# Output projection of a two-layer trunk: six of eight pairs of row blocks by seven half-size products

## What was changed

The first two pairs of the output projection stay as they are; the other six go through `seven`. The operand sums (three for each of eight block pairs) are made on VectorE between the residual rows of the plain pairs and lie where the mixers' outputs were; the difference that the seventh product needs (`xo3`) is made in place after the last plain row. The weight sums lie in the feed-forward's usual place. Residual rows have six buffers instead of four and are added by pairs in `residual_pair`. ScalarE stores the two rows of a pair as soon as both are added, and scales and squares them around the copies of the next pair; the last two rows are scaled and squared half by half and stored after that. The two halves of the sum over squares are multiplied after the second and third row of the up projection rather than after the first, and the reciprocal root is taken half by half. The semaphores for the row buffers, not shown, follow their new number.

```diff
@@ -175,7 +175,7 @@
     SIG2 = [x.rearrange("p (x t) -> p x t", x=2) for x in SIGP]
     ACC2 = fv(ACO, 2 * T).rearrange("p (x t) -> p x t", x=2)
     S0G = fv(ACO + 6 * T + 514, 512)
-    XR = [fv(STO, T), fv(STO + T, T), ACC[0], ACC[1]]
+    XR = [fv(STO, T), fv(STO + T, T), ACC[0], ACC[1], ACC[2], ACC[3]]
 
     HBO = B0
     HB = [fv(HBO, 1144), fv(HBO + 1144, 1144)]
...
@@ -257,6 +257,9 @@
     FXO = ([SWO + 2112 + 256 * i for i in range(4)] + [o_ + 1096 + 256 * i for i in range(4)]
            + [SQO + 256 * i for i in range(14)] + [EPO + 256 * i for i in (21, 32)])
     PLAIN = 6
+    OPLAIN = 2
+    OXO = [MIXO + 2240 + 256 * i for i in range(9)] + [MIXO + 5088 + 256 * i for i in range(15)]
+    U2O, U3O = fv(SWO + 1536, 512), fv(SWO + 2048, 512)
     TURN = ("D", 0, 1, 7)
 
     def raw(w):
...
@@ -266,7 +269,7 @@
 
     def depth(w):
 
-        return 8 if w[0] in ("P", "U") else 11
+        return 8 if w[0] in ("P", "U", "O") else 11
 
     def blocks(w):
 
...
@@ -298,6 +301,8 @@
 
         if w[0] == "U":
             return ("U", w[1], w[2] - 1) if w[2] not in (PLAIN, 22) else ("D", w[1], 0, 7) if w[2] == 22 else None
+        if w[0] == "O" and w[3] == OPLAIN:
+            return None
         if w[0] == "D" and w[3] == 0:
             return ("U", w[1], 22 * w[2] + 21)
         return before(w)
...
@@ -313,6 +318,10 @@
     def fx(i, k):
 
         return bv(FXO[8 * i + k], 512)
+
+    def ox(i, k):
+
+        return bv(OXO[8 * i + k], 512)
 
     def xrow(k):
         return XG[:, k, PRE:PRE + T]
...
@@ -578,6 +590,8 @@
                     pc = qslot("C", w, bank=banks[2])
                     if late == 1:
                         e.wait_ge(s.dve_done, at["ex", w[1]])
+                    if late == 5:
+                        e.wait_ge(s.dve_done, at["ox", w[1]])
                     e.wait_ge(s.dve_done, at["s1", w])
                     product("m5", pc, lambda k: summed(w, 1)[:, k, :], t1, fresh=True)
                     return pc
...
@@ -612,8 +626,8 @@
                     p6()
                     p2()
                 e.wait_ge(s.act_done, at["u2", w])
-                if late in (1, 3):
-                    e.wait_ge(s.dve_done, at["xd" if late == 1 else "xf3", w[1]])
+                if late in (1, 3, 5):
+                    e.wait_ge(s.dve_done, at[{1: "xd", 3: "xf3", 5: "xo3"}[late], w[1]])
                 product("m7", pa, lambda k: summed(w, 3)[:, k, :], t3)
                 if late != 2:
                     ends(0)
...
@@ -695,12 +709,33 @@
                 rest(("wo", l, m), 0, 16, lambda k: raw(w)[:, m, k, :], lambda k, a, b: mg(k)[:, a:b],
                      ready_g if m == 0 else None)
             at["wuse", w] = P.n
-            for m in range(2, 16):
+            def out_seven(p):
+
+                w = ("O", l, 0, p)
+                v = raw(w)
+                b = 4 * (p % 2)
+
+                def ends(x):
+                    t = PQ[b + 3] if x else qslot("h", w, bank=b + 3)
+                    for k in range(16):
+                        i = e.matmul(t[:, 81 * x:81 * x + 81], v[:, x, k, :], mg(k)[:, 1024:T], start=k == 0,
+                                     stop=k == 15)
+                    if x:
+                        P.done(i, "h", w)
+
+                seven(w, (b + 1, b, b + 2), lambda k: mg(k)[:, 0:512], lambda k: mg(8 + k)[:, 0:512],
+                      lambda k: mg(8 + k)[:, 512:1024], lambda k: ox(0, k), lambda k: ox(1, k),
+                      lambda k: mg(k)[:, 512:1024], lambda k: ox(2, k), ends, late=5 if p == OPLAIN else 0)
+                at["wuse", w] = P.n
+
+            for m in range(2, 2 * OPLAIN):
                 w = ("O", l, 0, m // 2)
                 landed(w)
                 first(("wo", l, m), 0, 16, lambda k: raw(w)[:, m % 2, k, :], lambda k, a, b: mg(k)[:, a:b])
                 rest(("wo", l, m), 0, 16, lambda k: raw(w)[:, m % 2, k, :], lambda k, a, b: mg(k)[:, a:b])
                 at["wuse", w] = P.n
+            for p in range(OPLAIN, 8):
+                out_seven(p)
 
             st = "f%d" % l
 
...
@@ -718,8 +753,10 @@
                     if g % 2 == 0:
                         landed(w)
                     first(("up", l, g), 0, 16, lambda k: raw(w)[:, g % 2, k, :], xg, ready if g == gs[0] else None)
-                    if g == 0:
-                        norm_sums(st, 0)
+                    if g == 1:
+                        norm_sums(st, 0, "q")
+                    if g == 2:
+                        norm_sums(st, 0, "p")
                 for g in gs:
                     w = ("U", l, g // 2)
                     rest(("up", l, g), 0, 16, lambda k: raw(w)[:, g % 2, k, :], xg, ready if g == gs[0] else None)
...
@@ -1119,19 +1156,62 @@
                 e.wait_ge(s.dve_done, at["c12", w])
                 A.done(act(out=sg2[:, :, 512:1024], in_=sg2[:, :, 512:1024], func=AF.Sigmoid), "sg2", l, j)
             fst = "f%d" % l
-            for m in range(16):
-                b_ = m % 4
+
+            def gained(m, ph):
+                a, b = (0, 512) if ph == "q" else (512, T)
+                e.wait_ge(s.dve_done, at["x1", l, m, ph])
+                g = PRM[:, O_NF + 16 * l + m:O_NF + 16 * l + m + 1]
+                A.done(act(out=XG[:, m, PRE + a:PRE + b], in_=XR[m % 6][:, a:b], func=AF.Copy, scale=g),
+                       "xg", fst, ph, m)
+
+            def squared(m, ph):
+                a, b = (0, 512) if ph == "q" else (512, T)
+                if m >= 3:
+                    e.wait_ge(s.dve_done, at["ssadd", fst, ph, m - 2])
+                dst = SIG[m % 2][:, a:b] if m else ss(fst, a, b)
+                A.done(act(out=dst, in_=XR[m % 6][:, a:b], func=AF.Square), "sq", fst, ph, m)
+
+            def stored(m):
+                XS[m % 6].by([e.dma_start(out=x1_d[m], in_=XR[m % 6])], "xs", l, m)
+
+            def row_out(m):
                 for ph in "qp":
-                    a, b = (0, 512) if ph == "q" else (512, T)
-                    e.wait_ge(s.dve_done, at["x1", l, m, ph])
-                    g = PRM[:, O_NF + 16 * l + m:O_NF + 16 * l + m + 1]
-                    A.done(act(out=XG[:, m, PRE + a:PRE + b], in_=XR[b_][:, a:b], func=AF.Copy, scale=g),
-                           "xg", fst, ph, m)
-                    if m >= 3:
-                        e.wait_ge(s.dve_done, at["ssadd", fst, ph, m - 2])
-                    dst = SIG[m % 2][:, a:b] if m else ss(fst, a, b)
-                    A.done(act(out=dst, in_=XR[b_][:, a:b], func=AF.Square), "sq", fst, ph, m)
-                XS[b_].by([e.dma_start(out=x1_d[m], in_=XR[b_])], "xs", l, m)
+                    gained(m, ph)
+                    squared(m, ph)
+
+            def row_kept(m):
+                e.wait_ge(s.dve_done, at["x1", l, m, "p"])
+                stored(m)
+
+            for m in range(2 * OPLAIN - 2):
+                row_out(m)
+                row_kept(m)
+            for p in range(OPLAIN, 8):
+                w = ("O", l, 0, p)
+                if p == OPLAIN:
+                    row_out(2 * p - 2)
+                    row_kept(2 * p - 2)
+                    first_copy(w)
+                    row_kept(2 * p - 1)
+                else:
+                    row_kept(2 * p - 2)
+                    row_kept(2 * p - 1)
+                    first_copy(w)
+                    row_out(2 * p - 2)
+                e.wait_ge(s.pe_done, at["m6", w])
+                if p > OPLAIN:
+                    e.wait_ge(s.dve_done, at["u23", ("O", l, 0, p - 1)])
+                A.done(act(out=U2O, in_=pq("A", w), func=AF.Copy), "u2", w)
+                row_out(2 * p - 1)
+                e.wait_ge(s.pe_done, at["m7", w])
+                A.done(act(out=U3O, in_=pq("A", w), func=AF.Copy), "u3", w)
+            for ph in "qp":
+                for m in (14, 15):
+                    gained(m, ph)
+                for m in (14, 15):
+                    squared(m, ph)
+            for m in (14, 15):
+                stored(m)
             at["xs_end", l] = tuple(x.n for x in XS)
 
             def history(u):
...
@@ -1747,11 +1828,11 @@
             def residual(m):
                 for ph, a, b_, src in lin("wo", m, 0):
                     if ph == "q":
-                        e.wait_ge(s.xr_landed[m % 4], at["xr", l, m])
-                    tt(XR[m % 4][:, a:b_], src, XR[m % 4][:, a:b_], ADD, "x1", l, m, ph)
-
-            def squares(m, sq):
-                for ph in "qp":
+                        e.wait_ge(s.xr_landed[m % 6], at["xr", l, m])
+                    tt(XR[m % 6][:, a:b_], src, XR[m % 6][:, a:b_], ADD, "x1", l, m, ph)
+
+            def squares(m, sq, halves="qp"):
+                for ph in halves:
                     a, b_ = (0, 512) if ph == "q" else (512, T)
                     e.wait_ge(s.act_done, at["sq", fst, ph, m])
                     own()
...
@@ -1759,11 +1840,65 @@
                     tt(d, d, sq[:, a:b_], ADD, "ssadd", fst, ph, m)
                     at["ss", fst, ph] = D.n
 
```

(90 more changed lines are left out.)

## The computation

```python
for l in range(DEPTH):                       # DEPTH = 2, D_MODEL = 2048
    xn = rmsnorm(x, norm_mix[l])
    ...
    merged = g[:, :, 0] * br_a + g[:, :, 1] * br_b + g[:, :, 2] * br_c + g[:, :, 3] * br_d
    x = x + merged @ w_o[l]
    h, st = causal_dwconv(rmsnorm(x, norm_ffn[l]) @ ffn_up[l], past_ffn[l], ffn_dw[l])
    h_g, h_v = jnp.split(h, 2, axis=-1)
    x = x + (jax.nn.silu(h_g) * h_v) @ ffn_down[l]
y = rmsnorm(x, norm_final)
```

## Baseline

| what | value |
| --- | --- |
| median of three runs | 3827.17 us |
| profiled execution: time, span of the slowest core | 3826.91 us, 3825.4 us |
| spans of the 8 cores | 3812.4 to 3825.4 us, granted clock 0.993 to 0.994 |
| busy: TensorE, VectorE, ScalarE | 97%, 66%, 33% |
| output projection of layer 0, 886.3 to 1001.8 us: TensorE, VectorE, ScalarE busy | 115.5, 43.9, 41.5 us |
| the same stretch: granted clock, DMA share | 1.00, 0.81 |
| copy of 128x512 out of PSUM by ScalarE, mean | 0.60 us |
| adding 128x512 out of PSUM by VectorE, mean | 0.70 us |
| row store from issue to landing, row load, in that stretch (medians) | 10.3 us, 9.0 us |

### Profiler output for the unedited kernel

One profiled execution on the slowest core, in us unless ns is written; L12 is line 12 of the kernel. 1 busy time (PEld: TensorE's weight loads), 2 busy tenths in 40 slices (PEclk: granted clock), 3 DMA queues, 4 the chain that ended last, 5 costly groups with the idle time before them and its releaser, 6 DMA issues.

```text
span 3825.4 us, 64444 instructions; the slowest of 8 cores (3812.4 to 3825.4 us)
## 1 busy us (share of the span) xinstructions
PE 3711.0 (97%) x23953; PEld 1849.8 (48%) x23953; DVE 2531.6 (66%) x3167; ACT 1244.9 (33%) x2091; POOL 148.5 (4%) x279
## 2 busy tenths in 40 slices
PE   6999999999999999999999999999999999999998
PEld 3444455544444445544444444455444444445545
DVE  4888744454588846886569895554437886478835
ACT  3212322223355403554321223222233552055503
POOL 0000000000000000000000000000000000000000
PEclk9999999999999999999999999999999999999999
DMA  9435154446644485445773233434484446754464
GB/s 226 82 59 85 30 98 72 83 75 186 133 82 83 105 196 130 83 81 128 188 161 73 57 62 69 83 72 81 94 217 90 81 79 142 188 99 89 77 165 129
DMA packets 89183, 412.56 MB, mean 108 GB/s; under 512 B 9904, under 2 KB 25520, under 8 KB 62512
## 3 DMA queue, kind: packets, MB, share of 16 engines
q0 software_dynamic: 40624, 272.91, 40.2%
q1 hardware_dynamic: 27936, 83.66, 6.9%
q10 hardware_dynamic: 20320, 51.87, 3.6%
HBM read 620.38 MB, written 60.91 MB: 178 GB/s over the span
## 4 chain that ended last, share of the span: by engine, by line
PE 75%; DVE 13%; issue 6%; DMA 4%; ACT 1%; SPq 1%; DVEq 0%; ACTq 0%
PE PS L569 40%; PE PS L383 10%; PE PS L374 10%; DVE AR L1343 8%; DVE AR L1340 5%; PE PS L667 2%; PE PS L661 2%; DMA AR<-sa 2%; PE PS L384 2%; PE PS L831 2%; PE PS L637 1%; PE PS L737 1%; DMA oc<-AR 1%; PE PS L759 1%; PE PS L475 1%
## 5 line engine op out<-in xcount | busy, mean ns | idle before, releaser
L569 PE MATMUL PS<-AR 128*128 128x512 bf16 x8715 | 1921.2, 379 | 36.6 <-DVE AR L1340 30.9
L569 PEld LDWEIGHTS PS<-AR 128*128 128x128 bf16 x8715 | 840.4, 98 | 1041.0 <-issue 59.5
L1340 DVE TENSOR_TENSOR AR<-AR 128x512 bf16<-128x512 bf16 (+13 forms) x1261 | 1014.0, 827 | 330.2 <-ACT AR L1099 204.7
L1340 DVE TENSOR_TENSOR AR<-PS,AR 128x512 f32<-128x512 f32 (+10 forms) x840 | 577.6, 703 | 837.5 <-ACT AR L1099 299.6
L1343 DVE SCALAR_TENSOR_TENSOR AR<-AR 128x1137 f32<-128x1137 f32 (+6 forms) x954 | 928.8, 1014 | 87.1 <-ACT AR L1174 40.4
L383 PE MATMUL PS<-AR 128*128 128x512 bf16 x2672 | 711.8, 383 | 23.5 <-DVE AR L1340 12.5
L374 PE MATMUL PS<-AR 128*128 128x512 bf16 x2608 | 601.5, 382 | 31.8 <-DVE AR L1362 18.2
L384 PE MATMUL PS<-AR 128*128 128x81 bf16 (+2 forms) x2672 | 536.6, 201 | 0.0
L383 PEld LDWEIGHTS PS<-AR 128*128 128x128 bf16 x2672 | 261.4, 98 | 348.1 <-issue 35.4
L374 PEld LDWEIGHTS PS<-AR 128*128 128x128 bf16 x2608 | 246.8, 98 | 322.4 <-issue 37.9
L1174 ACT ACTIVATE AR<-AR 128x1137 f32<-128x1137 f32 x176 | 219.5, 1247 | 188.1 <-DVE AR L1340 179.1
(11 more groups left out here) (146 smaller groups left out, 1655.7 us busy)
## 6 DMA issues: line engine op xcount, KB each, us to landing
AR<-wb POOLq DMA_DIRECT2D x152, 1024.0 KB, 8.7
AR<-wb POOLq DMA_DIRECT2D x22, 2048.0 KB, 17.1
x_d<-AR ACTq DMA_DIRECT2D x80, 552.5 KB, 12.1
AR<-x_d SPq DMA_DIRECT2D x80, 552.5 KB, 5.8
AR<-wd POOLq DMA_DIRECT2D x24, 1408.0 KB, 13.2
AR<-wr POOLq DMA_DIRECT2D x48, 256.0 KB, 7.0
AR<-x SPq DMA_DIRECT2D x16, 552.5 KB, 8.0
AR<-wd POOLq DMA_DIRECT2D x8, 896.0 KB, 9.5
```

The lines of the kernel that those rows point to most:

```text
L569: i = e.matmul(ps, lhs(k), rhs(k), start=fresh and k == 0, stop=k == n - 1, skip_group_check=True)
L1340: return D.done(e.tensor_tensor(out=out, in0=in0, in1=in1, op=op), *name)
```

## A guess before measuring

A ScalarE-VectorE loop of 16.1 us was to bound half-size pairs: 13 first, 1.7 wait, five periods, 95.2 us a layer against 90.1; some wait absorbed, 4.5 slower, 9 for both layers. Predicted 3836 us, range 3819 to 3844.

## Timing with the edit

Change in run time: +0.47%.

The change made the kernel slower: 3845.36 us (median of 10 runs) against 3828.49 us (10 runs of the kernel before), ratio 1.0047, 95% interval 1.0029 to 1.0065. By the ratio that is 18 us, about twice what was forecast. The medians are over all runs, the ratio over those in which both halves of the chip ran at full pace (eight of ten, 3838.05 to 3863.48 us, with the change). The profiled execution is the shortest of them: 3838.05 us, its slowest core 3836.5 us, 11.1 us more than the slowest core of the profiled execution before.

The account below looks back on a forecast made before the run.

Parts of the forecast that it names:

- TensorE's own work: Output projection, half-size pair: 56 half-size products take 12.1 us and 32 narrow ones 1.35, together 13.4 us against 15.02.
- The loop through ScalarE and VectorE: Output projection: VectorE's 7.7 us from third copy to last add plus ScalarE's 8.4 give 16.1 us a pair.
- the forecast's way to a gain: Strongest opposite case: store issues cost little, activations overlap more, loop closes in 14.3 us, 3820 us; over 0.2% faster 0.17.
- TensorE's clock, taken as full throughout: Output projection: TensorE's 13.4 us a half-size pair came from the earlier profile's product times; no term for a lower clock.
- The wait before the first half-size pair: Output projection: first half-size pair waits about 1.7 us for the last plain row's bank, behind VectorE's sums; later products fill it.
- The step into the up projection: From output projection to up projection: held neutral, since its first rows need nothing that comes later.
- The forecast of 4.5 a layer: Output projection: 95.2 us a layer against 90.1; with some of the wait absorbed, 4.5 us slower, 9 for both layers.

## Review

### Why the prediction had the direction right and missed the size

The prediction said slower, by 9 us; it was 18 us (ratio 1.0047, 1.0029 to 1.0065). The main cause is a loop through three engines: ScalarE's program put the first copy of a half-size pair behind the wait for VectorE's last residual add of the pair before and behind two store issues, TensorE's next products waited for that copy, and ScalarE's third copy, which starts VectorE's adds, waited for those products. The six pairs then follow each other every 15.7 us at full clock and 17.7 us in the 21 of 80 cases where TensorE fell to half clock, against 15.02 us in the plain form and 13.6 us of TensorE work. With only the first copy moved ahead of the add and the stores, the period was 14.75 us and none of 80 had the half clock.

- **TensorE's own work, 13.4 us a pair.** Right: with the loop's waits removed the pairs followed at 13.6 us, with one seam of 0.16 us left.
- **The loop through ScalarE and VectorE, 16.1 us a pair.** That there is such a loop, and its half from the third copy to the first, were right; the way back was not. The forecast ran it from the first copy to the third through ScalarE's treatment of two rows, 6.2 us. In the trace ScalarE had finished the rows and waited 0.4 us or more for TensorE's products before the third copy, in all 80 rounds (five a layer, two layers, eight cores); by that path it took 6.27 us. That the two lengths agree is luck. It matters because faster activations alone, the forecast's way to a gain, could not have closed this loop sooner, and because a slower TensorE lengthens it. The rest at full clock: VectorE's chain took 7.7 to 8.1 us (7.7 forecast; its own terms, 6.6 - 0.6 + 1.57, give 7.6, and ScalarE's 5.0 + 1.8 + 1.7 give 8.5 and not 8.4, which cancels). Two store issues in a row took 0.93 us on average (0.81 to 1.97) and not 1.7. The whole loop measured 15.7. Moving two links showed it: without the two issues 14.8 us, with 1.57 us of squares behind the adds 14.3 us, although no work was removed.
- **TensorE's clock, taken as full throughout.** This is the step that failed. The sum had a TensorE that waits nearly 3 us in each pair and didn't ask what it does to the clock, and it left TensorE's products out of the loop that a lower clock lengthens. Behind 21 of the 80 waits for the first copy, all of 1.96 to 2.96 us, the granted clock was 0.50, its level of 1.2 GHz, and there 24 products took 7.03 instead of 5.34 us. Such pairs are 2.0 us longer: 21 of 80 make 2.6 us a layer on the average core. The first half-size pair had it too, in 9 of 16 cases, 1.7 us each, 1.0 us a layer. The Trainium skill ("TensorE: Matmul & The Clock Gate", section "What's actually happening") has the two levels of 1.2 and 2.4 GHz and a gate that follows how busy the array has been; the trace agrees on both levels. The kernel before had shown it as well. In its down projection, timeline and windows of core 3:

```profile
1327.67 0.58 PE L569 MATMUL PS<-AR 128*128 128x512 bf16 x1 [2.08 <-DVE AR L1340]
...
1328.00:1329.00 1.00, 1.00 (x15) 0.95 (x14) 0.79 (x3) 0.00 (x0) 0.00 (x0) 0.50 0.00 0
```

  A wait of 2.08 us, and a granted clock of 0.50 behind it; waits of 1.8 us on the same core left it at 1.00, and so did another of 2.08 us. A wait of nearly 3 us a pair called for a term or at least a rival.
- **The wait before the first half-size pair, 1.7 us, partly filled later.** TensorE waited 2.5 us, and nothing filled it: the half-size pairs began 2.6 us later than the plain ones had. Its cause, the PSUM bank of the last plain row, was named rightly: with another bank it fell to 0.7 us, and the layer became 3.2 us shorter, half clock included, in the one execution taken.
- **The step into the up projection, neutral.** Right: from the end of the output projection to the narrow products of the first half-size up pair it took 103.5 instead of 103.8 to 104.1 us.

The sum for a layer, mean of 16 cases: 2.6 for the first wait, minus 1.6 for the first pair's saved products (15.0 - 13.4), 3.4 for five periods of 15.7 instead of 15.02, and 3.6 of half clock (2.6 and 1.0): 8.0 us. Measured from the same mark to the end of the output projection: 140.4 - 132.2 = 8.2. The forecast of 4.5 a layer comes near the first three, 4.4, but by luck: it had 1.1 for the wait (1.7 less what it held for filled), minus 2.0 for the first pair, and 5.4 for the five periods. The last term it did not have at all. Two layers make 15.5 us at the first half-size up pair, averaged over cores. Of that some 4 us came back in the rest of the kernel, 0.3 to 1.2 us at a time, and no run shows why: the cores' spans in the profiled executions grew by 11.3 us on average (3820.1 to 3831.4). The 18 us of the metric are over eight executions, of which the profiled one is the shortest; the slowest core decides, and the number of pairs at half clock differs from core to core (1 to 4 of 10). Whether that makes up the rest was not measured.

Ruled out: that VectorE, busy 74 instead of 44 us in the stage, had too much work (reordering it alone took 9.9 us a layer off the stretch from the gate's last product to the first half-size up pair, 243.9 to 234.0), and that crowded DMA queues made the pairs long (with the first copy moved alone, the same transfers, 14.75 us; with the stores issued later 14.8 us). DMA did bind in one other kernel: with all waits of the loop removed and the stores issued last, VectorE waited 6.9 to 10.7 us for the last residual rows in 4 of 16 cases, and of the 17 us expected for the two layers the average core gained 13.4 and the metric some 5 (ratio 0.9987, 0.9976 to 0.9997). The reason that TensorE's waits of much the same length led to half clock in some pairs and not in others was not found.

### What to carry to other kernels

When work is taken from the engine that bounds a stage, add up the loop that runs through the engines from one round to the next, in the order of their programs, before counting the gain: here 15.7 us against 13.4. Ask at each link which of two finishes last, the engine's own work before it or what it waits for: here it was TensorE's products and not ScalarE's rows. An instruction that the bounding engine waits for belongs ahead of waits, DMA issues and side work that it doesn't need; three such moves brought the period from 16.2 to 13.6 us. And a wait of TensorE costs more than its length where the clock falls behind it: put the price of the half clock, here 2.0 us a pair, into the sum. Stores that free a buffer still have to go out early.

### What the hardware showed that was not expected

- Waits of about 2 us were enough for the half clock, but not each time. In the changed kernel it followed 21 of 33 waits of 1.95 to 2.96 us and none of 47 shorter ones (the shortest before a half clock was 1.96 us, the longest without one 2.50 us). The wait before the first half-size pair was 2.45 to 2.51 us in all 16 cases, and 9 had the half clock. In the two kernels in which no wait within the pairs was over 1.43 us (first copy moved ahead; stores moved behind the third copy), none of 160 periods was longer than 15.3 us.
- Two store issues in a row on ScalarE took 0.81 to 1.97 us in the changed kernel (mean of 80 pairs 0.93) and 0.81 to 2.62 us (mean 1.35) in the kernel with the stores last, where nothing waited for them. The first took 0.33 us each time; the second varied. On the profiled core the pair of 1.97 us stands ahead of TensorE's longest wait, 2.96 us.
- The last row load of the output projection took 4.2 to 6.9 us from issue to landing in the changed kernel and 12.2 to 20.6 us in the kernel in which all waits of the loop were removed and the stores issued last.
